# Attention heads: scores of both key sets in one product per token tile, then both masks; outputs of two heads at once in the two column halves of TensorE

### What is the reference?

```python
    s_c = jnp.einsum('bgrsd,bgnd->bgrsn', qh, kc).astype(f32) * scale
    p_c = jax.nn.softmax(jnp.where(cmp_mask, s_c, NEG_INF), axis=-1) * cmp_mask
    o_cmp = jnp.einsum('bgrsn,bgnd->bgrsd', p_c.astype(vc.dtype), vc)
...
        s = jnp.einsum('bgrqd,bgqkd->bgrqk', qb, ks).astype(f32) * scale
        p = jax.nn.softmax(jnp.where(smask, s, NEG_INF), axis=-1)
        o_s = jnp.einsum('bgrqk,bgqkd->bgrqd', p.astype(vs.dtype), vs)
...
        s = jnp.einsum('bgrqd,bgkd->bgrqk', qb, kw).astype(f32) * scale
        p = jax.nn.softmax(jnp.where(wmask, s, NEG_INF), axis=-1)
        o_w = jnp.einsum('bgrqk,bgkd->bgrqd', p.astype(vw.dtype), vw)
...
    o = g[0] * o_cmp + g[1] * o_sel + g[2] * o_win
```

### What does the change do?

- `head_scores`: for a token tile one product takes both key sets, with a moving view and an output view of two runs (`[2, n]`, 2x128 columns for the first tile; for the second 2x256, which is 512 in a row). The products of both tiles come first, then both masks, each mask one bf16 product of 2x128 columns whose moving view reads `cmaskb` twice.
- `head_out` becomes `heads_out(j)` for heads 2j and 2j+1, in rounds 6, 8, 10 and 12 in place of one head in each of the rounds 5 to 12. For each of the five products of a head it issues that of the even head into column half 0 and then that of the odd head into column half 1, with the same value matrix as weights. One semaphore count per pair.
- `PTb` and `PcT` get a second buffer for odd heads, in `ntok[:, 1, :]`, which is free then; the even one stays in the arena with the same total size.
- ScalarE and VectorE copy into the buffer of the head's parity; ScalarE's drain of `OB[0]` stays once per pair and in the same round.

```diff
-        if 0 <= i - 5 < NH:
-            sched.append(("head_out", i - 5))
+        if i in (6, 8, 10, 12):
+            sched.append(("heads_out", i // 2 - 3))
...
-        PTb = view("f", 2 * 384).rearrange("p (b t) -> p b t", b=2)
+        turned_even = view("f", 1024)
         MPT = view("f", 384)
-        PcT = view("f", 256)
...
+        turned = [turned_even, ntok[:, 1, :]]
+        PTb = [v[:, 0:768].rearrange("p (b t) -> p b t", b=2) for v in turned]
+        PcT = [v[:, 768:1024] for v in turned]
...
                 for s in range(TT):
                     n = (s + 1) * P
-                    for b in range(2):
-                        mm(SC[s][:, b * T:b * T + n], qT[64 * g:64 * g + 64, r, s * P:(s + 1) * P],
-                           kT[64 * g:64 * g + 64, b, 0:n], start=True, stop=False, skip_group_check=True)
-                        last = mm(SC[s][:, b * T + s * P:b * T + n], identb[:, :], cmaskb[:, :],
-                                  start=False, stop=True, skip_group_check=True)
+                    mm(SC[s].rearrange("p (b t) -> p b t", b=2)[:, :, 0:n], qT[64 * g:64 * g + 64, r, s * P:(s + 1) * P],
+                       kT[64 * g:64 * g + 64, :, 0:n], start=True, stop=False, skip_group_check=True)
+                for s in range(TT):
+                    last = mm(SC[s].rearrange("p (b t) -> p b t", b=2)[:, :, s * P:(s + 1) * P], identb[:, :],
+                              cmaskb.rearrange("p (a t) -> p a t", a=1).to_broadcast([P, 2, P]),
+                              start=False, stop=True, skip_group_check=True)
                 last.then_inc(score_done, 1)
...
+            def heads_out(j):
+                g = 2 * j // NR
+                pe.wait_ge(pt_copied[0], 2 * j + 2)
+                pe.wait_ge(pt_copied[1], 2 * j + 2)
+                if j:
+                    pe.wait_ge(o_copied, j)
+
+                def both(cols, value, weights, **flags):
+
+                    for half in range(2):
+                        last = mm(OB[0][64 * half:64 * half + 64, cols], weights, value[half],
+                                  tile_position=(0, 64 * half), skip_group_check=True, **flags)
+                    return last
+
+                for b in range(2):
+                    both(slice(0, T), [PTb[half][:, b, 0:T] for half in range(2)], vS[:, 0, b, 64 * g:64 * g + 64],
+                         start=(b == 0), stop=False)
+                    both(slice(P, T), [PTb[half][:, b, T:T + P] for half in range(2)], vS[:, 1, b, 64 * g:64 * g + 64],
+                         start=False, stop=False)
+                both(slice(0, T), [PcT[half][0:NCMP, :] for half in range(2)], vc[0:NCMP, g, :],
+                     start=False, stop=True).then_inc(o_done, 1)
...
-                    A(PTb[:, 0, :], PT[0][:, 0:384], ACT.Copy)
-                    A(PcT[0:NCMP, 0:P], PT[0][0:NCMP, 384:512], ACT.Copy).then_inc(pt_copied[0], 1)
-                elif kind == "head_out":
-                    h = item[1]
-                    if h % 2:
-                        act.wait_ge(o_done, h + 1)
-                        A(oT[:, h // 2, :], OB[0][:, 0:T], ACT.Copy).then_inc(o_copied, 1)
+                    A(PTb[h % 2][:, 0, :], PT[0][:, 0:384], ACT.Copy)
+                    A(PcT[h % 2][0:NCMP, 0:P], PT[0][0:NCMP, 384:512], ACT.Copy).then_inc(pt_copied[0], 1)
+                elif kind == "heads_out":
+                    act.wait_ge(o_done, item[1] + 1)
+                    A(oT[:, item[1], :], OB[0][:, 0:T], ACT.Copy).then_inc(o_copied, 1)
...
-                    cp(PTb[:, 1, :], PT[1][:, 0:384])
-                    cp(PcT[0:NCMP, P:2 * P], PT[1][0:NCMP, 384:512]).then_inc(pt_copied[1], 1)
+                    cp(PTb[h % 2][:, 1, :], PT[1][:, 0:384])
+                    cp(PcT[h % 2][0:NCMP, P:2 * P], PT[1][0:NCMP, 384:512]).then_inc(pt_copied[1], 1)
```

More of the change, by code:

```diff
@@ L877, in head_turn @@
                 last.then_inc(pt_done, 1)
[L879 to L886, removed]
-                    pe.wait_ge(o_copied, j)
-                for b in range(2):
[L889 to L894, removed]
+            def heads_out(j):
[3 more added lines that the diff above has]
+                if j:
+                    pe.wait_ge(o_copied, j)
+                def both(cols, value, weights, **flags):
[3 more added lines that the diff above has]
+                    return last
+                for b in range(2):
+                    both(slice(0, T), [PTb[half][:, b, 0:T] for half in range(2)], vS[:, 0, b, 64 * g:64 * g + 64],
[4 more added lines that the diff above has]
+                     start=False, stop=True).then_inc(o_done, 1)
             def ml_scores(m):
@@ L1063, in _ @@
                     head_turn(item[1])
-                elif kind == "head_out":
-                    head_out(item[1])
+                elif kind == "heads_out":
+                    heads_out(item[1])
                 elif kind == "ml_scores":
```

### What did one profiled run look like?

The page is one execution under the profiler, slowest core; times in us unless marked ns, Lnnn a source line. Parts: engine busy times, 40 slices in busy tenths (PEclk is TensorE's granted clock), DMA queues, the critical chain, the costliest instruction groups (busy, mean ns, idle before and its releaser), DMA issues.

```text
span 1344.6 us, 18996 instructions
## 1 busy us (share of the span) xinstructions
PE 1132.5 (84%) x6216; PEld 458.1 (34%) x6217; DVE 318.2 (24%) x726; ACT 194.0 (14%) x361; POOL 16.3 (1%) x45
## 2 busy tenths in 40 slices
PE   4999999999799999999877776767787787777895
PEld 1887676774233333333211111111221221112231
DVE  1135221242322113222112211211112212111134
ACT  1122221101111111111111111111111111111112
POOL 3000000000000000000000000000000000000000
PEclk9999999999699999999988878887988898889898
DMA  9996444536299999699999999999999999999993
GB/s 344 294 381 200 157 156 157 184 123 214 109 368 417 418 417 374 250 386 418 418 417 417 417 418 418 418 418 418 418 417 417 417 418 418 418 417 418 417 382 142
DMA packets 108208, 464.89 MB, mean 346 GB/s; under 512 B 15700, under 2 KB 35288, under 8 KB 72344
## 3 DMA queue, kind: packets, MB, share of 16 engines
q1 hardware_dynamic: 107128, 462.49, 86.9%
q0 software_dynamic: 576, 1.26, 0.4%
q10 hardware_dynamic: 480, 0.79, 0.2%
HBM read 463.47 MB, written 1.05 MB: 345 GB/s over the span
## 4 chain that ended last, share of the span: by engine, by line
PE 49%; DMA 26%; SPq 20%; issue 2%; DVE 2%; ACT 1%; DVEq 0%; ACTq 0%
DMA stage<-in_exp_w_dram 24%; SPq L510 19%; PE SC L1126 9%; PE PJ L687 9%; PE PJ L1197 7%; PE PJ L1098 3%; PE PJ L693 3%; PE PJ L945 2%; PE SC L1135 2%; DMA stage<-in_ada_w_dram 2%; PE PT L1143 2%; PE OB L1143 1%; PE OB L743 1%; PE SC L863 1%; PE PJ L1106 1%
## 5 line engine op out<-in xcount | busy, mean ns | idle before, releaser
L1126 PE MATMUL SC<-stage 128*32 128x512 f32 (+1 forms) x2240 | 417.9, 701 | 160.2 <-DMA stage<-in_exp_w_dram 121.1
L1126 PEld LDWEIGHTS SC<-stage 128*32 128x32 f32 (+1 forms) x2240 | 96.2, 126 | 472.8 <-DMA stage<-in_exp_w_dram 302.1
L1197 PE MATMUL PJ<-stage 128*32 128x512 f32 (+1 forms) x1120 | 169.8, 596 | 0.8 <-DMA stage<-in_exp_w_dram 0.8
L1836 DVE TENSOR_SCALAR stage<-SC 128x512 f32<-128x512 f32 x35 | 24.2, 692 | 524.1 <-PE SC L1126 524.1
L687 PE MATMUL PJ<-nT,stage 128*128 128x256 f32 x512 | 116.0, 386 | 2.2 <-DVE nT L1537 2.2
L687 PEld LDWEIGHTS PJ<-nT,stage 128*128 128x128 f32 x512 | 97.3, 192 | 24.0 <-issue 11.0
L1440 ACT ACTIVATE stage<-stage 128x512 f32<-128x512 f32 x35 | 22.0, 630 | 485.3 <-DVE stage L1836 485.3
L1197 PEld LDWEIGHTS PJ<-stage 128*32 128x32 f32 (+1 forms) x1120 | 47.6, 119 | 120.6 <-issue 113.0
L1098 PE MATMUL PJ<-ntok,stage 128*64 128x512 f32 x288 | 77.9, 664 | 4.3 <-DVE stage L1795 4.3
L1445 ACT ACTIVATE stage<-PJ 128x512 f32<-128x512 f32 x35 | 20.9, 597 | 230.1 <-PE PJ L1197 230.1
L1795 DVE TENSOR_SCALAR stage<-stage 128x64 f32 x72 | 15.0, 251 | 164.0 <-issue 164.0
(11 more groups left out here) (324 smaller groups left out, 738.4 us busy)
## 6 DMA issues: line engine op xcount, KB each, us to landing
stage<-in_exp_w_dram SPq DMA_DIRECT2D x384, 1024.0 KB, 20.7
stage<-in_ada_w_dram SPq DMA_DIRECT2D x24, 1024.0 KB, 10.3
stage<-in_w_in_dram SPq DMA_DIRECT2D x19, 1024.0 KB, 9.6
stage<-in_w_out_dram SPq DMA_DIRECT2D x4, 1024.0 KB, 4.8
stage<-in_w_in_dram SPq DMA_DIRECT2D x8, 256.0 KB, 5.2
stage<-in_w_up_nsa_dram SPq DMA_DIRECT2D x1, 2048.0 KB, 7.8
stage<-in_w_up_ml_dram SPq DMA_DIRECT2D x1, 2048.0 KB, 7.7
xres<-in_x_dram SPq DMA_DIRECT2D x1, 1024.0 KB, 16.0
```

Of the source, the lines that this page charges most:

```text
L1126: last = mm(out_, lhs[:, 0:n], quarter(rows, q), tile_position=(0, col), skip_group_check=True, **flags)
L1197: last = mm(XB[r0:r0 + n, :], lhs, weights(ch, (k % 2) * D + half * HD, (k % 2) * D + (half + 1) * HD), start=first, stop=final, tile_posi ...
L1836: ts_(two(glu), HH[:, :, 0:HD // 2], LIMIT, None, ALU.min).then_inc(glu_min, 1)
```

### How long did it take before?

| | |
|---|---|
| median of three runs | 1346.53 us |
| the profiled execution's own time | 1346.62 us |
| its span | 1344.6 us |
| mean granted TensorE clock | 0.925 |
| TensorE busy (matmuls) | 1132.5 us, 84% |
| TensorE weight loads | 458.1 us, 34% |
| VectorE busy | 318.2 us, 24% |
| ScalarE busy | 194.0 us, 14% |
| chain that ended last | TensorE 49%, DMA 26%, SyncE's queue 20% |

### What was predicted before the run?

It took the kernel for a TensorE-bound front and an expert stage bound by its weights. Outputs 7.9, turns 0.2 and scores 7.1 less 0.2 of standing made 15.0 us off 1346.6: 1331.6 us, range 1328.5 to 1337.5.

### What happened to the run time?

Change in run time: -0.99%.

The changed kernel took 1332.95 us in the median of four runs (1331.68 to 1333.63), the kernel before 1345.92: a ratio of 0.9901, with a 95% interval of 0.9886 to 0.9916. That is 13.0 us less, where 15.0 were forecast; the interval reaches from 11.3 to 15.3 us. In the profiled execution the span fell from 1344.6 to 1329.6 us, by 15.0.

What follows compares the result with a forecast made beforehand.

Steps and rivals of the forecast that it cites:

- TensorE's time in the heads is the front's time: Heads: TensorE is busy in 129.00 of 129 us, so a microsecond taken out there comes off the front.
- Outputs: Head outputs: a pair in two column halves takes 2.07 us against 4.04, saving 7.9 us for four pairs.
- column halves don't overlap: Rival on the outputs: a pair keeps 4.04 us, 7.9 us stay, total 1339.5 us; chance 5%.
- the slower one: Rival on the outputs: alternating column halves drains the array, 0.32 us per alternation, total 1352.3 us; chance 2%.
- the one in which the second half's weight loads lie open: Rival on the outputs: 20 unhidden loads of 0.137 us make a pair 4.8 us, total 1342.6 us; chance 2%.
- its 17%: Bound on the outputs from the compression's 2.07 against 1.77 us: short matmuls' weight loads could add 0.3 us in all.
- Scores: Head scores: going in and out of the 64-row tile once gives 1.84 us a head, saving 7.1 us in all.
- the prediction's 0.21 and 0.11: Head scores: fixed microseconds per product and per mask, from going between a 64-row tile and the full array.
- The bound for views of two runs: Head scores: views of two runs of 128 columns at half rate would cost 5.1 us in all; nothing was taken.
- Turns: Turns of heads 1, 3, 5, 7 follow a projection, not an output: 0.97 instead of 1.02 us, 0.2 us saved.
- The first head: Head 0's turn: TensorE arrives before VectorE ends and stands 0.13 us and a hand-over, 0.2 us lost.
- To the end: Behind the heads: the expert stream begins earlier by the whole saving; 1.5 us either way allowed for the clock.

Runs made afterwards that it cites:

- e5: The changed kernel with each token tile's mask directly behind its joined product (product, mask, product, mask); 1334.64 us.
- e8: The kernel before, products and masks still alternating and outputs head by head, but keys padded with zeros to 128 rows; 1337.95 us.
- e6: The changed kernel with the scores in four separate products, then four separate masks, without joined views; 1329.59 us.
- e3: The changed kernel run again without further edit, in five rounds; 1329.56 us, ratio 0.9869 to the kernel before.
- e9: The changed kernel run a third time without further edit; 1332.23 us, ratio 0.9897 to the kernel before.
- e1: The kernel before with only the new scores, outputs as before; 1339.12 us, ratio 0.9943 to the kernel before.
- e2: The changed kernel with the old scores, so only the outputs' part of the change; 1338.64 us, ratio 0.9932 to the kernel before.
- e4: The changed kernel with keys, compressed values and probabilities padded to 128 rows; 1328.12 us, ratio 0.9861 to the kernel before.
- e10: The padded version e4 run once more beside the changed kernel; 1327.81 us, ratio 0.9870 to the kernel before.

### Why was the prediction right, and which steps missed?

It said 1331.6 us, range 1328.5 to 1337.5; the measured 1332.95 lies in it. (Its own terms put the ends at 1328.7 and 1337.7.) That the total came so near is in part luck: the three comparisons gave 13.0, 17.5 and 14.2 us, and the second would have missed the forecast saving of 15.0 by more than the first did. The mechanism is better judged by the heads' stretch, 15.68 us shorter.

*TensorE's time in the heads is the front's time.* Right: the variants moved the heads' stretch by what the steps in it moved, to 0.1 us (7.10 and 8.60 for the parts, 15.68 for the change, 7.86 for the padding; against the change 8.01 more for head by head and 2.68 less for all padded). `e5` was 182.86 us long, 2.11 more than the change: 8 x 0.30 less the 0.28 that the first head no longer loses.

*Outputs.* The forecast was 2.07 for a pair, measured 2.03; 8.0 saved against 7.9. The rival that column halves don't overlap fell, the slower one too (no fixed time between halves), and so did the one in which the second half's weight loads lie open: loads of the two halves start 0.01 us apart or less, and the pair takes 2.03 us where that rival had 4.8. The Trainium skill ("TensorE: Matmul & The Clock Gate", Part 3: Packing small matmuls) lets a load overlap with running matmuls only when the row group differs; this trace does not follow it, since loads for one half run beside matmuls of the same rows. Two readings under this term were not exact. The bias products at 405.41 us, taken for 32-row, 64-column tiles, are of 32 columns in the trace; those of 64 columns, at 378.46, take 1.02 us, which says the same. And the 2.07 us of the compression also hold two products of line 818 (starts at 81.91 and 82.13), so its 17% was no clean bound. The 15-row products did overlap (144.92 and 144.93).

*Scores.* 1.84 was forecast, 1.81 measured, 7.4 saved against 7.1. The reason given, the change of tile, was tested: it holds (`e8`, `e5`), and the prediction's 0.21 and 0.11 are close to the open weight loads of 0.18 and 0.10. The bound for views of two runs can be dropped (`e5`, `e6`). The title of the change names the joined product, and that half of it does next to nothing; the order does it. The Trainium skill ("TensorEngine Tiling (Array Packing)", Key Properties) says that changing the tiling mode drains the engine. `e8` agrees in that the time goes with the changes, 2.73 us with them and 1.69 without; what the rows show of it is that the first load behind a change begins with its own matmul.

*Turns: the step that was mis-sized.* I counted 0.05 us for each of four turns, the difference of two distances between starts (0.97 and 1.02). The chain of waits, which goes by ends, has the projection at 7.10 us either way and the turn at 0.87 us behind a projection and 1.02 behind outputs; the first three transposes take 0.33 and 0.48. By starts the missing 0.09 hides in the projection: it takes 7.01 us when transposes follow (114.99 to 122.00) and 7.10 when outputs do (140.56 to 147.66). The four rounds gave 0.15 each, 0.6 and not 0.2. Behind outputs the transposes' first weight load begins with its matmul, at 145.50; behind a projection it begins earlier (132.38 for 132.60).

*The first head.* 0.2 us of standing was forecast, 0.28 lost: the first weight load of the turn lies open, 0.22 us, and the rest is the wait.

The terms as measured: 8.0 + 0.6 + 7.4 - 0.3 = 15.7, which is the stretch's 15.68. The forecast's 15.0 was 0.7 short.

*To the end.* Here I allowed 1.5 us for the clock and nothing for the weight stream, which was too little. From the first output product to the first expert sums in 64-row tiles it took 101.33 us before and 99.47, 100.42 and 100.43 in the three profiles of the changed kernel. From the mark in the middle to the last sum but one:

| profile | from | to | us |
|---|---|---|---|
| before | 621.46 | 1320.53 | 699.07 |
| changed, first | 604.77 | 1305.58 | 700.81 |
| `e3`, changed again | 604.48 | 1303.33 | 698.85 |
| `e9`, changed a third time | 605.25 | 1304.25 | 699.00 |
| `e1`, `e2` | 613.63, 615.48 | 1312.43, 1314.02 | 698.80, 698.54 |
| `e4`, `e10` | 603.66, 602.74 | 1302.21, 1301.56 | 698.55, 698.82 |

The first profile lost 1.7 us here against before, though its DMA moved 418 GB/s from 650 to 1260 us like that of before; the others lost nothing. From mark to mark the first profile adds up: it came to the first mark 0.46 us late, saved 15.68 in the heads and 1.86 up to the first expert sums, and lost 0.39 and 1.74 behind them, together 14.95 of the 15.0 us by which the span fell. So the saving is not given back systematically. I read the 13.0, 17.5 and 14.2 us of three comparisons as one saving of 15.7 with scatter around it; the profiles, one for each comparison, fit that but don't prove it. What made this stage longer once stays open.

### What carries over to other kernels?

Where small tiles and full-array products alternate on TensorE, look at the distance between starts, not at the busy time: the engine is "busy" in all of it, and here 1.04 of 2.73 us went when the tile no longer changed. Look also at whether the next weight load begins before its matmul; at the changes of tile read here it didn't. Group by tile, or pad the short side with zeros if the columns stay the same; joining instructions was worth 0.02 us a head. Products that fill half the columns should be issued in pairs, neighbour by neighbour. And a saving in a TensorE-bound stage comes out at the end only if the stage behind it starts when this one is done; marks in the chain of both traces show that better than the total.

### What I had not expected

- Padding the keys to 128 rows, which doubles the rows read, made the scores of the kernel before 1.04 us shorter a head, more than the change's reordering did (0.92).
- The clock fell to 1.2 GHz again inside the first expert block (1.92 against 1.02 us for the same products) in the three profiles with the earliest start, while TensorE was busy in 5.96 us or more of the 6 in which it fell.
- Transposes take 0.15 us longer behind outputs in the column halves than behind a full-array projection (0.48 and 0.33 us for the first three), and 0.22 us longer (0.55) in every profile in which the first turn waited for VectorE.
